# Sum of squares over eight feature chunks: one strided reduction, or three halving additions

## The diff under test

Both places that sum the squares over the chunks, `norm` and the last stage, call a new helper. It adds the upper half of the chunks to the lower, in place, twice, and then the last two chunks into the result. Between the additions VectorE waits for its own semaphore.

```diff
+            def add_chunks(sq, total):
+
+                for half in (4, 2):
+                    tt(sq[:, 0:half, :], sq[:, 0:half, :], sq[:, half:2 * half, :],
+                       ALU.add).then_inc(step.sem, step.plus())
+                    dve.wait_ge(step.sem, step.value())
+                tt(total, sq[:, 0, :], sq[:, 1, :], ALU.add).then_inc(sums_ready.sem, sums_ready.plus())
+
...
                 if stats:
                     dve.wait_ge(squares_made.sem, squares_made.next())
-                    v.tensor_reduce(total, sq.rearrange("p k t -> p t k"), AX_X,
-                                    ALU.add).then_inc(sums_ready.sem, sums_ready.plus())
+                    add_chunks(sq, total)
...
             dve.wait_ge(squares_made.sem, squares_made.next(DK))
-            v.tensor_reduce(partial, squares.rearrange("p k t -> p t k"), AX_X,
-                            ALU.add).then_inc(sums_ready.sem, sums_ready.plus())
+            add_chunks(squares, partial)
```

## The program it belongs to

```python
def rmsnorm(x, g):
    xf = x.astype(jnp.float32)
    y = xf * lax.rsqrt(jnp.mean(xf * xf, axis=-1, keepdims=True) + EPS)
    return (y * g).astype(x.dtype)
```

## The kernel as it stood

| | before |
|---|---|
| time, median of 3 | 1978.63 us (1976.62 to 1979.69) |
| span of the profiled execution | 1975.1 us |
| PE busy | 1885.6 us (95%) |
| DVE busy | 1298.1 us (66%) |
| ACT busy | 966.6 us (49%) |

### Profiler output for the unedited kernel

One profiled execution on the slowest core, in us unless ns is written; L12 is line 12 of the kernel. 1 busy time (PEld: TensorE's weight loads), 2 busy tenths in 40 slices (PEclk: granted clock), 3 DMA queues, 4 the chain that ended last, 5 costly groups with the idle time before them and its releaser, 6 DMA issues.

```text
span 1975.1 us, 36463 instructions
## 1 busy us (share of the span) xinstructions
PE 1885.6 (95%) x14979; PEld 1829.2 (93%) x14979; DVE 1298.1 (66%) x1606; ACT 966.6 (49%) x1082; POOL 5.1 (0%) x31
## 2 busy tenths in 40 slices
PE   6989899999998899999999999999999999899997
PEld 6988799999985699999999999999999999799997
DVE  5968677777667487777556667555656556656555
ACT  5744555455463565555344445434544435544333
POOL 1000000000000000000000000000000000000000
PEclk9989999999997799999999999999999999899999
DMA  5632146555531145545554554555545554126551
GB/s 181 188 111 87 63 153 209 172 201 186 170 129 64 35 158 191 189 160 195 180 183 159 169 191 151 192 172 189 183 138 191 191 179 162 65 90 210 173 188 64
DMA packets 237638, 309.17 MB, mean 157 GB/s; under 512 B 8186, under 2 KB 213752, under 8 KB 237560
## 3 DMA queue, kind: packets, MB, share of 16 engines
q1 hardware_dynamic: 236520, 308.03, 47.4%
q10 hardware_dynamic: 1040, 0.03, 0.0%
HBM read 306.99 MB, written 1.05 MB: 156 GB/s over the span
## 4 chain that ended last, share of the span: by engine, by line
PE 59%; DVE 3%; ACT 1%; issue 1%; DVEq 0%; ACTq 0%
PE ps L566 13%; PE ps L567 13%; PE ps L568 13%; PE ps L592 6%; PE ps L594 6%; PE ps L595 6%; DVE weights_lo L1608 1%; PE ps L818 1%; ACT weights_hi L1056 1%; PE ps L804 0%; DVE residual L1661 0%; PE ps L789 0%; DVE normed_lo L1673 0%; DVE scratch L1679 0%; DVE scratch L2235 0%
## 5 line engine op out<-in xcount | busy, mean ns | idle before, releaser
L566 PE MATMUL ps<-normed_hi,weights_hi 128*128 128x256 f32 x3200 | 919.8, 287 | 17.5 <-DVE normed_lo L1673 10.9
L567 PE MATMUL ps<-normed_lo,weights_hi 128*128 128x256 f32 x3200 | 909.8, 284 | 0.0
L568 PE MATMUL ps<-normed_hi,weights_lo 128*128 128x256 f32 x3200 | 909.5, 284 | 0.0
L1608 DVE TENSOR_TENSOR weights_lo<-raw_weights,weights_hi 128x2048 fp32r<-128x2048 f32 x290 | 663.4, 2289 | 279.0 <-ACT weights_hi L1056 278.8
L1056 ACT ACTIVATE weights_hi<-raw_weights 128x2048 fp32r<-128x2048 f32 x290 | 551.2, 1904 | 296.2 <-PE ps L568 120.3
L566 PEld LDWEIGHTS ps<-normed_hi,weights_hi 128*128 128x128 f32 x3200 | 618.6, 193 | 23.1 <-issue 11.0
L567 PEld LDWEIGHTS ps<-normed_lo,weights_hi 128*128 128x128 f32 x3200 | 618.4, 193 | 3.2 <-issue 2.9
L568 PEld LDWEIGHTS ps<-normed_hi,weights_lo 128*128 128x128 f32 x3200 | 618.3, 193 | 0.0
L592 PE MATMUL ps<-down_in_hi,weights_hi 128*128 128x256 f32 x1440 | 409.7, 285 | 6.7 <-DVE down_in_lo L1693 3.6
L594 PE MATMUL ps<-down_in_lo,weights_hi 128*128 128x256 f32 x1440 | 408.5, 284 | 0.0
L595 PE MATMUL ps<-down_in_hi,weights_lo 128*128 128x256 f32 x1440 | 408.4, 284 | 0.0
(11 more groups left out here) (241 smaller groups left out, 1134.5 us busy)
## 6 DMA issues: line engine op xcount, KB each, us to landing
raw_weights<-in_ffn_w_gate_up_dram SPq DMA_DIRECT2D x88, 1024.0 KB, 5.1
raw_weights<-in_ffn_up_w_dram SPq DMA_DIRECT2D x44, 1024.0 KB, 5.1
raw_weights<-in_ffn_w_down_dram SPq DMA_DIRECT2D x44, 1024.0 KB, 4.9
raw_weights<-in_ffn_down_w_dram SPq DMA_DIRECT2D x22, 1024.0 KB, 4.9
raw_weights<-in_ssd_in_w_dram SPq DMA_DIRECT2D x20, 1024.0 KB, 5.3
raw_weights<-in_a_w_in_dram SPq DMA_DIRECT2D x14, 1024.0 KB, 5.0
raw_weights<-in_attn_in_w_dram SPq DMA_DIRECT2D x12, 1024.0 KB, 5.2
raw_weights<-in_ssd_out_w_dram SPq DMA_DIRECT2D x8, 1024.0 KB, 4.9
```

What stands on the lines that cost most here:

```text
L566: mm(o, hi, h_hi[:, k, :], start=(k == 0 and a == 0), stop=False, skip_group_check=True)
L567: mm(o, hi, h_lo[:, k, :], start=False, stop=False, skip_group_check=True)
L568: last = mm(o, lo, h_hi[:, k, :], start=False, stop=(k == DK - 1), skip_group_check=True)
L1608: tt(w_lo[:, s, :], raw[:, s, :], f32(w_hi[:, s, :]), ALU.subtract).then_inc(lo_split.sem, lo_split.plus())
```

## Measured

About level: a run takes 0.39% less time than it did.

| | before | with the change |
|---|---|---|
| time, median | 1978.63 us (5 runs, 1976.62 to 1980.83) | 1971.16 us (5 runs, 1967.24 to 1975.24) |
| ratio | | 0.9961, 95% interval 0.9948 to 0.9973 |
| span of the profiled execution | 1975.1 us | 1970.4 us |
| DVE busy | 1298.1 us | 1280.3 us |

The change makes the kernel 0.39% faster, 7.5 us by the medians, where 3.3 us were forecast. A second set of runs of the same kernel had the ratio 0.9964 (0.9950 to 0.9977).

A forecast was written before the change was run, and what follows sets the result against it. TensorE, busy for 95% of the span, was taken to bound the kernel. Opening 1.45 us, last stage 1.2 us and waits for the sum 0.6 us made 3.3 us (0.16%): likeliest 1975.3 us, range 1972.5 to 1978.5 us.

The forecast's parts named there:

- what VectorE saves: In each norm, three additions replace one strided reduction; each saves VectorE about 1.45 us, the last one 1.2 us.
- the stated way to become slower: Between the additions: each of two waits costs 1 us, three additions take 4.3 us, kernel about 1980 us.
- the opening: The reduction stands ahead of the weight splitting, for which TensorE waits 1.73 us; 1.45 us of that go.
- the end: Last stage: nothing hides the reduction, TensorE waits 2.67 us for the sum, and 1.2 us go.
- the waits for the sum itself: In most norms the sum is needed later; TensorE waits for the reduction itself 2 times, 0.6 us in all.
- the other norms give nothing, since the time of VectorE there is idle time won: Norms outside the opening, the end and the two waits for the sum: a shorter reduction there gains nothing.

## Review

### Why the prediction was wrong

The outcome is 7.5 us faster (0.39%, interval 0.27% to 0.52%); 3.3 us were forecast, with at most 6.1 us as the range's end. What was missed for the most part: in two of the blocks VectorE was late for TensorE, and a sum that is 1.5 us shorter made each of these blocks 1.3 us shorter.

- **Right: what VectorE saves.** Three additions of 1024, 512 and 256 elements were put at 2.4 us in place of 3.9 us; they took 2.41 us, and 12 sums together 17.8 us less. The wait ahead of the last of them cost 0.04 us, so the stated way to become slower, 1 us for each wait, did not occur.
- **Right at the same clock: the opening and most of the end.** The forecast gave the opening 1.45 us, and the trace of the first pair has 1.5 us. The matmul that waits for the split weights starts 6.12 to 6.17 us after the start of the sum in the three profiles with the reduction there, and 4.67 us in all five with the halving additions. But in two of these five the clock fell to 0.72 right behind (28 to 32 us), and VectorE took out the first product 13.1 us after the start of the sum, as in the kernel before, against 11.6 us in the other three. The other two profiles with the reduction, in which the clock fell too, have 14.6 and 15.6 us there, so the additions gain in these as well. The forecast gave the last stage 1.2 us for the shorter sum, and that is what the sum gives (from 3.62 to 2.41 us). The stage gained 1.6 us, as the four matmuls on the sum took 0.60 us against 1.01 us, at granted clocks of 1.00 (1962 to 1963 us) and 0.50 (1966 to 1968 us), the upper and the lower of the two levels, 2.4 and 1.2 GHz. This part is luck of the run: in two of the five profiles they took 0.91 us.
- **Undersized: the waits for the sum itself.** TensorE's two waits for the sum, in the norms behind the two convolution blocks, were put at 0.6 us in all by the matmul's wait. The weight load ahead of the matmul had waited longer, 1.0 us in all, and the two norms gave 0.53 and 0.58 us, 1.1 us in all.
- **The step that failed: "the other norms give nothing, since the time of VectorE there is idle time won".** The forecast put this term at nothing and gave no row for it. It holds in a plain feed-forward block, where TensorE waited nowhere between the sum and the first down product (no wait of it from 1759 to 1800 us in the kernel before). It doesn't hold in the two blocks with a convolution. There VectorE has the taps of the convolution to do between the sum and the first down product (four multiply-adds of 0.42 us behind each of two products), and the list of TensorE's waits of the kernel before had the trace of it: four waits for `down_in_lo`, 3.1 us in all, the two long ones at the start of these blocks. With the change each of the two blocks became 1.3 us shorter (194.30 to 192.98 us, 194.33 to 192.99 us). With the change in the norms of these two blocks alone the kernel took 1976.68 us against 1979.33 us; with the change everywhere but there the blocks stood at 194.3 us again; with VectorE kept busy for 1.48 us behind the early sum the wait came back with 1.21 us; and a reduction of 3.39 us more in the kernel before made each block 3.4 us longer. For these two blocks the cause is shown: VectorE's occupied time between the sum and the first down product. It is not an earlier reciprocal root: counted from the squares, the root is ready after 9.76 us before and 9.74 us with the change. The root is the next limit, though: VectorE now takes the next product right behind it, at 9.77 us in place of 11.08 us, so that of the 1.5 us saved 1.3 us count.
- **The sum, in place of the forecast:** 1.5 (opening) + 2 x 1.3 (convolution blocks) + 2 x 0.55 (norms behind them) + 1.6 (end) = 6.8 us, against 7.5 us measured, with an interval of 5.3 to 10.3 us. The remaining 0.7 us is no more than scatter can be: the runs of one kernel differ by 6 to 12 us, and go with the granted clock, 1.12 us for 0.001 of it. At an equal clock the gain is 5.4 us with a standard error of 0.4 us, 1.4 us below the sum; both profiles of the kernel with the change are 1.4 us longer in the last attention than all others, which no experiment explains. So the sum stands by its stretches, and the total is settled to about 1.5 us only. Of the kernel with the 1.48 us behind the sum, a run at 0.973 took 1970.13 us and one at 0.965 took 1981.09 us.
- **The range.** Its lower end, 1972.5 us, left room for 2.8 us beyond the forecast, and what was missing from the forecast is 3.5 us by the sum above, before any scatter; the median of the kernel before alone moved by 0.7 us between two sets of runs.

The Trainium skill, page "VectorE: DVE Perf Modes", section "Rules for kernel authors", calls `tensor_reduce` the slowest operation of VectorE and advises restructuring. The trace agrees for this shape: 3.9 us for 2048 elements against 2.29 us for an elementwise subtraction of as many. The same table tells to keep the number of operations small rather than that of semaphores; here the measurement says the other, as three operations with two waits (2.41 us) beat one (3.91 us).

### What to carry to other kernels

Whether a shorter instruction off the critical engine is worth anything is decided stage by stage: follow its engine's queue from it to the next point where the critical engine waits, in each kind of stage, and look in the list of waits for one that sits at the start of such a stage. Look also for what comes next behind the engine that is relieved: here the reciprocal root ended the gain after 1.3 of 1.5 us. A gain of a few us in a kernel whose runs scatter by 6 to 12 us is better read from the length of the stretches in the trace than from five times. Those at a steady clock agreed to 0.1 us between runs of one kernel (the convolution blocks); the opening, where the clock changed, differed by 1.5 us. Where times are compared, compare them at the same granted clock too.

### What the runs showed of the hardware

- The reduction over the eight chunks, which lie 256 elements apart, took 3.9 us for 2048 elements, 1.9 ns an element, and 3.39 us for 1792, the same; in the last stage it took 3.62 us. VectorE's reductions over elements that lie side by side are faster: in the same kernel one that takes the maximum from 128x512 to 128x2 takes 686 ns, 1.3 ns an element, and one from 128x256 to 128x2 takes 420 ns; between the two that is 1.04 ns an element, as much as an addition of two operands. Whether the distance, the number of results (256 against 2) or the operation makes the difference no run here tells. An addition takes in two operands for 1.04 ns and so gets rid of a chunk for half the price of a step of that reduction.
- The lower clock level falls in other places of the same program from run to run. In the two profiles of the kernel with the change the granted clock from 28 to 32 us was 1.00 in one and 0.72 in the other; from 570 to 690 us it was 0.77 before and 0.76 after. The row of a stretch can also miss it: from 0 to 40 us the row has 1.00 for the kernel before and 0.91 for the one with the change, but the matmuls of before took 0.41 us each until 23.0 us and 0.28 us from there on, so the lower level was there too. The first fence is the row of before, the second that of after (busy us of PE, PEld, DVE, ACT and POOL, then clock, DMA share, GB/s).

```profile
0.00:40.00 40.00, 25.26 (x169) 24.58 (x169) 19.90 (x25) 19.87 (x22) 5.06 (x31) 1.00 0.64 197
```

```profile
0.00:40.00 40.00, 24.98 (x169) 24.13 (x169) 19.98 (x31) 20.70 (x23) 5.05 (x31) 0.91 0.64 197
```

The Trainium skill, page "TensorE: Matmul & The Clock Gate", section "What's actually happening", says that the number of matmuls at the lower clock differs between runs of one kernel, by where the start of the kernel falls. The traces agree that it differs: the kernel with the extra 1.48 us behind the sum had, in its two profiles, mean clocks of 0.974 and 0.965 and spans of 1970.7 and 1979.4 us.
